# Moving the logarithm of the softmax denominator one step later in a fused attention stage

### What is the reference?

```python
DILATION_PATTERNS = ((128, 1), (512, 4), (2048, 16))
...
for window, dilation in DILATION_PATTERNS:
    o, lse = dilated_band_attention(q, k, v, dilation, window // (2 * dilation))
    outs.append(o)
    lses.append(lse)
weights = jax.nn.softmax(jnp.stack(lses, axis=0), axis=0)
attn = jnp.einsum("pbhs,pbhse->bshe", weights, jnp.stack(outs, axis=0))
```

### Which lines change?

L is no longer said in the step of its block's last value product, but at the end of the step after, behind that step's exponential; M and ms follow one step later too.

```diff
             if s["kind"] == 4:
                 u = (s["hp"] * 8 + s["w"]) * 2 + s["h2"]
-                say(("L", u))
-                later.append([1, ("M", u)])
+                later.extend([[1, ("L", u)], [2, ("M", u)]])
                 if s["h2"]:
-                    later.append([2, ("ms", u // 2)])
+                    later.append([3, ("ms", u // 2)])
```

### Where does the old version spend its time?

How to read it: one execution, slowest core, us unless ns; L and a number is a source line. 1 busy time by engine, 2 the same in 40 slices (tenths; PEclk the granted TensorE clock), 3 DMA queues, 4 the chain that set the end, 5 groups by cost and what they waited for, 6 DMA issues and landing times.

```text
span 2164.7 us, 43718 instructions; the slowest of 8 cores (2128.0 to 2164.7 us)
## 1 busy us (share of the span) xinstructions
PE 1923.5 (89%) x15296; PEld 1150.0 (53%) x15296; DVE 1146.9 (53%) x2089; ACT 868.6 (40%) x1245; POOL 424.8 (20%) x745
## 2 busy tenths in 40 slices
PE   5898799698998998883599999999999999999996
PEld 3454466365664655462255555555546555565562
DVE  4454456266654554452365564755646656465552
ACT  3332355365656776672133232332323323233230
POOL 9200310503113040402301202102021020210202
PEclk9999999799999999975699999999999999999998
DMA  8873885955936253236753553535535345353441
GB/s 191 203 208 101 220 163 170 127 168 136 194 105 118 63 69 113 57 68 127 192 165 126 175 174 122 177 131 168 183 122 174 134 158 193 113 177 117 149 141 59
DMA packets 240295, 311.24 MB, mean 144 GB/s; under 512 B 140752, under 2 KB 177744, under 8 KB 238416
## 3 DMA queue, kind: packets, MB, share of 16 engines
q1 hardware_dynamic: 170032, 249.70, 37.6%
q0 software_dynamic: 70048, 58.73, 14.2%
HBM read 261.19 MB, written 83.89 MB: 159 GB/s over the span
## 4 chain that ended last, share of the span: by engine, by line
PE 68%; DVE 9%; issue 8%; ACT 6%; DMA 5%; SPq 2%; POOL 1%; DVEq 0%; ACTq 0%; POOLq 0%
PE ps L718 14%; PE ps L701 10%; PE ps L707 10%; PE ps L484 8%; PE ps L579 5%; PE ps L679 5%; PE ps L636 4%; PE ps L619 2%; PE ps L491 2%; DVE d_tt L1082 2%; DVE d_aT L1041 2%; DVE d_y L1063 2%; PE ps L603 2%; DMA d_mx<-mixTd 2%; PE ps L615 2%
## 5 line engine op out<-in xcount | busy, mean ns | idle before, releaser
L707 PE MATMUL ps<-d_x1T,d_wb 128*128 128x512 bf16 x1408 | 336.0, 380 | 27.1 <-DVE d_aT L1041 27.1
L701 PE MATMUL ps<-d_x1T,d_wb 128*128 128x258 bf16 x2816 | 346.0, 274 | 1.3 <-POOL d_x1T L1207 1.3
L857 ACT ACTIVATE d_tt<-ps,s_pp 128x512 f32<-128x512 f32 x176 | 136.8, 777 | 499.6 <-PE ps L701 499.6
L701 PEld LDWEIGHTS ps<-d_x1T,d_wb 128*128 128x128 bf16 x2816 | 275.2, 98 | 73.2 <-issue 1.5
L718 PE MATMUL ps<-d_wfo_b,d_aT 128*128 128x512 bf16 x1408 | 305.2, 379 | 0.0
L1155 POOL TENSOR_TENSOR c_pw<-c_pw,s_m 128x768 bf16<-128x768 bf16 x72 | 121.5, 1701 | 690.0 <-ACT c_pw L779 689.8
L1082 DVE SCALAR_TENSOR_TENSOR d_tt<-ps,s_pp,d_tt 128x512 f32<-128x512 f32 x176 | 131.9, 749 | 193.5 <-ACT d_tt L857 193.5
L718 PEld LDWEIGHTS ps<-d_wfo_b,d_aT 128*128 128x128 bf16 x1408 | 137.7, 98 | 166.2
L707 PEld LDWEIGHTS ps<-d_x1T,d_wb 128*128 128x128 bf16 x1408 | 131.2, 97 | 171.4 <-issue 34.8
L992 DVE TENSOR_TENSOR c_pt<-c_pt,s_m 128x1024 bf16<-128x1024 bf16 (+1 forms) x192 | 127.9, 666 | 146.9 <-ACT c_pt L779 145.7
L579 PE MATMUL ps<-c_qt,c_kt 64*128 64x64 bf16 (+3 forms) x1992 | 174.0, 229 | 21.2 <-ACT c_pt L779 14.9
(11 more groups left out here) (129 smaller groups left out, 2538.1 us busy)
## 6 DMA issues: line engine op xcount, KB each, us to landing
d_wb<-wfis SPq DMA_DIRECT2D x176, 512.0 KB, 4.4
a_xf<-x SPq DMA_DIRECT2D x32, 512.0 KB, 5.9
p_xs<-xTd SPq DMA_DIRECT2D x64, 256.0 KB, 4.6
d_xr<-x SPq DMA_DIRECT2D x32, 512.0 KB, 7.1
x1d<-d_y POOLq DMA_DIRECT2D x32, 512.0 KB, 5.8
d_x1r<-x1d SPq DMA_DIRECT2D x32, 512.0 KB, 4.0
out<-d_y POOLq DMA_DIRECT2D x32, 512.0 KB, 3.9
wfis<-w_fi POOLq DMA_DIRECT2D x44, 256.0 KB, 8.3
```

Of the source, the lines that this page charges most:

```text
L701: i = e.matmul(bank(2 * (n % 2) + half, 258), lhsT=w[:, dc, 0:128], rhs=x1Ts[:, dc, half * 256: half * 256 + 258], start=(dc == 0), stop=( ...
L707: i = e.matmul(bank(4 + n % 2), lhsT=w[:, dc, 128:256], rhs=x1Ts[:, dc, 1:513], start=(dc == 0), stop=(dc == 7))
L857: e.activation(out=tt_[n % 3][:], in_=AP(ps, (n % 2) * 1024 + 1, [[4096, 128], [512, 2], [1, 256]]), func=AF.Identity, scale=pp[:, 72 + c ...
```

### What were the times without the change?

| | |
|---|---|
| median of 3 runs | 2160.6 us (2156.82 to 2162.92) |
| profiled execution | 2166.22 us |
| its span, slowest core | 2164.7 us (other cores from 2128.0) |
| TensorE busy | 1923.5 us, 89% |
| VectorE busy | 1146.9 us, 53% |
| ScalarE busy | 868.6 us, 40% |
| L (line 787), waiting for TensorE in front of it | 149.4 us in 86 of 96 times |
| TensorE busy from 960 to 1000 us | 25.2 of 40 us |

### Did it help?

New time over old: 0.9968, so close to no change.

| | before | after |
|---|---|---|
| median, 13 runs each | 2161.28 us | 2156.04 us |
| ratio, 95% interval | | 0.9968 (0.9954 to 0.9982) |
| profiled execution, its span | 2166.22 us, 2164.7 us | 2150.45 us, 2148.9 us |
| mean span of the 8 cores, profiled execution | 2151.0 us | 2138.0 us |

The kernel is a little faster, by 0.3%, 0.2 to 0.5% with the interval. The medians are over all 13 runs, while the ratio leaves out the slow ones, 2 before (2291 and 2367 us) and 4 after (2186 to 2298 us; in these, half of the cores had a lower granted clock than the others). The two profiled executions lie further apart than the medians, since the one of before was among the longer ones; sizes are therefore taken from the ratios, and the traces are used to see where the time lies.

The account below looks back on a forecast made before the run. The prediction took TensorE as carrying the fused stage, with only its waits to win: some 16.5 us gone, about 7.5 us of new waits, some 9 us remaining, so 2151 us, between 2140 and 2165.

Parts of the forecast that it names:

- half of the transposes' 18.0 us and half of the scores' 14.9 us go, 16.5 us in all: Fused stage, 270 to 1000 us: TensorE's waits for the rotated q/k tile and for exponentials halve, some 16.5 us less.
- the copy of the projection no longer stands behind the logarithm: ScalarE, fused stage: the projection's copy no longer queues behind logarithm and wait, so rotation and transposes come earlier; no separate size.
- the wait for the denominator's product grows from 5.2 us by about 7.5 us: Value product, fused stage: VectorE's 1.02 us product comes a step later behind a further mask, adding about 7.5 us of waits.
- the strongest way to a slower end, 22 us of new waits and 2166 us: Fused stage: VectorE delivers the product 0.25 us late for most of 96 blocks; some 22 us of waits, about 2166 us.
- the last stage starts earlier by as much as the fused one is shorter: Last stage, following the fused one: starts earlier by the some 9 us that remain as gain.

### Why was the prediction right, and by which errors?

**The main cause.** The change is two changes of opposite sign. The logarithm behind the next exponential is worth 2.1%: moved alone, the kernel took 2118.44 us against 2162.35 us. The product moved along with it stands on VectorE behind a further step's work, a mask that waits for an exponential and, where projections or the convolution branch run, their operations too; this takes back 1.8%, the step from the ratio 0.9788 to the 0.9968 measured. The proof is the product put back ahead of that work with the late logarithm and the late store kept: ratio 0.9786, and TensorE's wait for the product down from 38.3 to 2.5 us.

**Result and range.** 2151 us were predicted, a gain of 9 us; the measured median is 2156.04 us, inside the stated 2140 to 2165 us, and the ratio means a gain of 6.9 us (0.32% of 2161.28). Direction and net size were right, but as the difference of two terms that were both far too small, about 46 us gained and 39 us lost where 16.5 and 7.5 us stood. That the two errors nearly cancelled was luck.

**Step: half of the transposes' 18.0 us and half of the scores' 14.9 us go, 16.5 us in all.** As a sum of these two waits it was close: with the logarithm alone late the transposes wait 3.8 us and the scores 11.8 us, 17.3 us less. As the gain in time it was too small by far, for the late logarithm alone is worth 2161.28 x 0.0212 = 46 us. The mechanism was right: in the kernel with the whole change ScalarE's standing at the logarithm fell from 149.4 to 3.1 us. What the sum left out are waits at other lines, among them those of the convolution for VectorE (12.6 to 9.2 us), of the value product for the denominator's product (5.2 to 2.5 us) and of the projection's matmuls for VectorE (4.2 to 1.6 us), and the busy time. In the fused stage TensorE's idle time fell from 92.2 to 60.2 us, by 32.0 us, and its busy time by another 11.9 us at a granted clock of 0.955 instead of 0.946.

**Step: the copy of the projection no longer stands behind the logarithm.** Right, and by the traces the larger half. With the logarithm put behind that copy in its own step (and, in 14 of 96 blocks, behind an operation of the convolution branch), the transposes' waits went from 18.0 to 4.1 us and the kernel to 0.9881 of its time.

**Step: the wait for the denominator's product grows from 5.2 us by about 7.5 us.** It grew by 33.1 us, to 38.3 us in 43 waits, and that cost 39 us (2161.28 x 0.0180). The prediction named a further mask and the product of 1.02 us, but did not lay them beside what TensorE has left to do before the value product. In one block near 947 us, when the mask starts, VectorE has 0.69 + 1.00 us of mask and product before it and TensorE only 0.95 us to the end of its scores, so the value product waited 0.92 us. The 43 waits are 0.9 us long on average, 38.3 / 43. It also left out that more than a mask can stand there: 16 of the waits, 12.1 us, came directly behind a projection's rotation, and 9, 13.7 us, behind the convolution branch.

**Step: the strongest way to a slower end, 22 us of new waits and 2166 us.** Its size of waits was exceeded, and its end did not come, since the gain was larger too. With product and store alone late the kernel took 2231.74 us, 3.2% more: without the late logarithm the change would have been a clear loss. The two moves do not add, -2.1% and +3.2% give -0.3%. Why the product's move costs more when the logarithm stays in place is read from the trace: 51.2 of its 74.4 us of waits come in 16 blocks in which the product stands behind a projection's rotation, the rotation behind the projection's copy, and the copy behind the logarithm. With the late logarithm the copy stands ahead of it. No kernel with the product late and only the copy ahead was run.

**Step: the last stage starts earlier by as much as the fused one is shorter.** Right: from the end of the fused stage to the end of the span, core means are 1168.0 us before and 1166.2 us after, and 1167.1 to 1168.1 us in the four kernels with parts of the change or another order of it.

**Queue order.** VectorE did the product behind a mask although the product's inputs were there: in one block the reciprocal was ready at 945.60 us, the mask waited 1.59 us for its exponential, and the product started at 947.47 us, right behind it. The Trainium skill, in "TensorE: Matmul & The Clock Gate", section "Architectural detail: the array is 16× 32×32, not 1× 128×128", says that ScalarE and VectorE take their queues strictly in order; this trace agrees, with these 1.87 us.

### What carries over to other kernels?

When a small operation is moved out of one in-order queue's way, look at what its consumer now stands behind in the next queue: move each link of the chain by itself, and place the consumer ahead of instructions that wait for something newer. For the slack of a moved operation, follow the chain from its last releaser to the waiter, through all that stands in front of it in its queue, and compare it with what the waiter has left to do; counting steps does not give it. A small net result can hide two large ones: here 2.1% gained and 1.8% lost.

### What did the runs show of the hardware?

Short waits, spread over a stage, went along with a longer busy time of the same matmuls. With product and store alone late, the granted clock was 0.87 and 0.86 in two stretches of 50 us, with waits at one line of up to 3.8 us; the kernel before had 1.00, the 2.4 GHz level, at the same times of its run, with other parts of the work in them. These means lie between the two levels, so part of those stretches ran at 1.2 GHz. Closer up, TensorE was busy 1.20 us from 475 to 480 us, with one wait of 3.80 us and a granted clock of 1.00, and from 480 to 485 us it was busy throughout at 0.66. Over the fused stage the mean clock fell from 0.946 to 0.896, and the same matmuls were busy 26.4 us longer, 652.1 against 678.5 us, beside 42.1 us more of idle time. In the other direction, with the logarithm alone late, 32.0 us less idle time came with 11.9 us less busy time. The Trainium skill, in "TensorE: Matmul & The Clock Gate", "Part 1: The HAM clock gate", says that the engine's recent activity sets its clock, full or half; the rows here agree in direction. No run here held the idle time constant while changing the clock, so the link is read from these rows and was not isolated.
